# Low halves of the input projection's weights: subtracted by GpSimd, or by VectorE between its mixer steps

## The chip, the core and the metric

The kernel runs on one core of a Trainium2 chip. The metric is device time in microseconds (us). Five engines run their own instruction lists and meet only through semaphores: TensorE (PE in the rows; PEld are its weight loads), VectorE (DVE), ScalarE (ACT), GpSimd (POOL), and SyncE (SP), which here only issues DMAs.

## The reference, cut to what matters

One layer of a streaming encoder, for 512 new tokens of a prompt and 64 of a running stream (576 in all), width 2048:

```
h = rms(x) * ln1
parts = split(h @ w_in)                      # 2048 -> 6672, four mixers' head groups
ya = ssd(parts)      yb = hgrn2(parts)       # chunkwise recurrences
yc = fox(parts)      yd = rglru(parts)       # attention, gated recurrence
x = x + concat(ya, yb, yc, yd) @ w_out
x = x + (silu(rms(x) @ w_gate) * (rms(x) @ w_up)) @ w_down
```

All is computed to fp32 accuracy. The products run on rounded numbers, so each factor a is cut in two: `a_hi`, its rounded value, and `a_lo = a - a_hi`. A product is then `w_hi*x_hi + w_hi*x_lo + w_lo*x_hi`, three matmuls in place of one.

## The kernel before, in words

**Blocks and half blocks.** Phase 1 is the input projection, phase 2 the output projection, phase 3 the gated feed-forward net. In phase 1 the columns of `w_in` are taken in 53 blocks of 128 (`BLOCKS`; `N1 = 53`); block 0 holds the small gate columns. A block has 2048 rows, two half blocks of 8 row tiles. Half block v (0 to 105) belongs to block v // 2. One half block is 48 matmuls of 288 columns on TensorE.

**The way of a half block.** SyncE loads block n into `raw[n % 2]`, once the low parts of block n-2 are made (`sp.wait_ge(S["lo_done"], 2 * n - 2)`). ScalarE copies it into `w_hi[v % 4]` (`hi_half`), but not before TensorE has used half block v-4. Then one subtraction of 128x1024 makes `w_lo[v % 4]`; before, GpSimd does it in `lo_half` and counts `lo_done`. TensorE's `gemm_half` waits for `lo_done >= v + 1`. The 32 half blocks of `w_out` in phase 2 (106 to 137) pass through the same ring of four.

**The order of the work.** `plan_phase1` writes one list, `ORDER`, of tasks: `("half", n, h)` and `("stage", mixer, unit, step, u)`. PE, ACT and DVE each walk this one list and do their own share of a task. At a half task 2n+h TensorE multiplies it, ScalarE makes the high part of half block 2n+h+3, three ahead; DVE, before, does nothing there. The list begins: half 0, 1, 2, 3, step 0 of `small`, half 4 to 9, step 1 of `small`, step 0 of `ssd` unit 0, half 10, 11, 12, step 1 of `ssd`, half 13, and so on, one mixer step or two after most half blocks.

**The steps the prediction speaks of.** `small`, step 0, on DVE (L1793 to L1851) is a chain of some 40 instructions, each waiting for the one before: it evacuates block 0, then a logarithm as a series (`scalar_tensor_tensor` on 128x580, a reciprocal ahead of it), cumulative sums and decays. In it ScalarE makes one exponential. `ssd`, step 0, is four convolutions on DVE: two copies, one `tensor_scalar` and three `scalar_tensor_tensor` each. In `ssd` steps 4 to 7 DVE scales attention, in 6 and 8 it makes `sd_yv`. `hgrn` has eight steps with level-wise exponentials.

**GpSimd** besides makes constants: an identity and three masks early, and `level_mask` for `hgrn` with one memset and 14 `affine_select`s. Before, these stand between half blocks 13 and 21.

Helpers record many operations on one line: L1705 and L1713 are DVE's `tensor_tensor` and `scalar_tensor_tensor`, L1709 and L1710 its `tensor_scalar`, L1179 is ScalarE's activation, L713 GpSimd's subtraction, L761 a matmul.

Of the kernel before, what the change touches and what calls it, by code (L numbers as in the profile page):

```python
# [6 lines left out]
ALU = mybir.AluOpType  # L7
AX = mybir.AxisListType
F32 = mybir.dt.float32
# [19 lines left out]
LEVELS = 7  # L29
# [93 lines left out]
N1 = len(BLOCKS)  # L123
N2 = KT
# [137 lines left out]
def hybrid_layer(nc, a, o):  # L262
# [4 lines left out]
    with ctx:  # L267
# [212 lines left out]
        def raw_half(n_half):  # L480

            block, h = raw[(n_half // 2) % 2], n_half % 2
            src = block[:, h * 8 * P:(h + 1) * 8 * P].rearrange("p (k c) -> p k c", k=8)
            return src, *[w[n_half % RING][:, :].rearrange("p (k c) -> p k c", k=8) for w in (w_hi, w_lo)]
# [6 lines left out]
        S = {}  # L491
# [207 lines left out]
        @block.gpsimd  # L699
        def _(pool):  # L700
            own = Own(pool, "pool_step")
            own.step(pool.memset(ones[:, :], 1.0))
            own.step(pool.memset(const[:, :], 0.0))
            own.step(pool.memset(const[:, 0:1], EPS))
            own.mark(pool.affine_select(out=ident[:, :], in_=ones[:, :], compare_op=ALU.is_equal, fill=0.0, base=0,
                                        pattern=[[-1, P]], channel_multiplier=1), "ident_made")

            def lo_half(u):

                value, at = u if isinstance(u, tuple) else (u, u)  # L710
                pool.wait_ge(S["hi_done"], value + 1)
                src, hi, lo = raw_half(at)
                pool.tensor_tensor(lo, src, hi.bitcast(F32), ALU.subtract).then_inc(S["lo_done"], 1)  # L713

            lo_half(0)
            lo_half(1)
            lo_half(2)
            lo_half(3)

            pool.wait_ge(S["h_lo_made"], KT)  # L720
            pool.wait_ge(S["xt_spilled"], 64)
            lo_half(4)
            own.mark(pool.affine_select(out=tri[:, :], in_=ones[:, :], compare_op=ALU.is_ge, fill=0.0, base=0,
                                        pattern=[[1, P]], channel_multiplier=-1), "consts_made")
            own.step(pool.affine_select(out=ident_r[:, :], in_=ones[:, :], compare_op=ALU.is_equal, fill=0.0, base=0,
                                        pattern=[[-1, P]], channel_multiplier=1))
            own.step(pool.memset(block_ones[:, :], 0.0))
            own.step(pool.affine_select(out=maskneg[:, :], in_=block_ones[:, :], compare_op=ALU.is_ge, fill=NEG, base=0,
                                        pattern=[[-1, P]], channel_multiplier=1))
            own.step(pool.memset(block_ones[0:64, 0:64], 1.0))  # L730
            own.step(pool.memset(block_ones[64:P, 64:P], 1.0))
            lo_half(5)
            for u in range(6, 14):
                lo_half(u)
            own.step(pool.memset(level_mask[:, :, :], 1))
            for lv in range(LEVELS):
                lo_half(14 + lv)

                h = 1 << lv
                m = level_mask[:, lv, :].rearrange("p (c b j) -> p c b j", c=4, j=h)  # L740
                own.step(pool.affine_select(out=m, in_=m, compare_op=ALU.is_ge, fill=0.0, base=0,
                                            pattern=[[0, 4], [-2 * h, 64 // h], [0, h]], channel_multiplier=1))
                last = pool.affine_select(out=m, in_=m, compare_op=ALU.is_ge, fill=0.0, base=h - 1,
                                          pattern=[[0, 4], [2 * h, 64 // h], [0, h]], channel_multiplier=-1)
                if lv < LEVELS - 1:
                    own.step(last)
            own.mark(last, "consts_made")
            before = 2 * (N1 + N2)
            done = 14 + LEVELS
            whole = (before - done) // 4  # L750
            with pool.Fori(0, whole) as i:
                for j in range(4):
                    lo_half((i * 4 + (done + j), done + j))
            for u in range(done + whole * 4, before):
                lo_half(u)


        @block.tensor
        def _(pe):
# [278 lines left out]
            for task, after in zip(ORDER, ORDER[1:] + [("end",)]):  # L1038
                if task[0] == "half":
                    _, n, h = task  # L1040
                    middle = fox_middle(after)
                    if h == 0 and n >= 2:
                        pe.wait_ge(S["evac_done"], n - 1)
                    m = gemm_half(2 * n + h, 2 * n + h, h, pair[n % 2], 0 if n == 0 else None, middle)
                    m.then_inc(S["half_used"], 1)
                else:
                    _, kind, n, s, u = task
                    if kind == "fox" and s in FOX_STEPS and not middle:
                        fox_item(n, FOX_STEPS[s][0])
                    mixers[kind](n, s, u)  # L1050
                    middle = None
# [123 lines left out]
        def _(act):  # L1175
# [329 lines left out]
            for task, after in zip(ORDER, ORDER[1:] + [("end",)]):  # L1505
                if task[0] == "half":
                    _, n, h = task
                    middle = fox_middle(after)
                    hi_half(2 * n + h + 3, 2 * n + h + 3)
                    if (n, h) == (0, 0):  # L1510
                        load_small()
                    if (n, h) == (N1 - 1, 1):
                        split_y(range(12))
                    if middle:
                        fox_act_item(*middle)
                    if h == 1:
                        evacuate(n)
                else:
                    _, kind, n, s, u = task
                    if (kind, s) == ("ssd", 0) and u > 0:  # L1520
                        store_y(u - 1)
                    if kind == "fox" and s in FOX_STEPS and not middle:
                        fox_act_item(n, FOX_STEPS[s][0])
                    mixers[kind](n, s, u)
                    middle = None
# [174 lines left out]
        def _(dve):  # L1700
            own = Own(dve, "dve_step")
            V = nc.vector

            def tt(out, x, y, op):
                return V.tensor_tensor(out, x, y, op)  # L1705
# [31 lines left out]
            for c, (t_0, n) in enumerate(CHUNKS[:4]):  # L1737
                for q in range(4):
                    i = 4 * c + q
# [396 lines left out]
                                ALU.mult), "y_done")  # L2136

            mixers = {"small": small, "ssd": ssd, "hgrn": hgrn, "fox": fox, "lru": lru}
            for task in ORDER:
                if task[0] == "stage":  # L2140
                    _, kind, n, s, u = task
                    mixers[kind](n, s, u)


            def split_y(ks):
# [295 lines left out]
```

## Time and profile before

| | |
|---|---|
| time, median of 3 runs | 2698.66 us (2696.8 to 2702.49) |
| the profiled execution | 2696.0 us, its span 2694.3 us, mean granted clock 0.994 |
| phase 1, half blocks 0 to 105 | from 33 us to about 948 us of the span |
| GpSimd | 138 subtractions, 106 of them in phase 1 |

The span goes from the first to the last instruction; the execution's own time is 1.7 us longer. Idle time of an engine costs something only where TensorE waits for it.

### The profile page before, as it was taken

What the parts mean: (1) busy time and instruction counts of PE and PEld (TensorE: products, weight loads), DVE (VectorE), ACT (ScalarE), POOL (GpSimd) and SP (SyncE); (2) the same over time, 40 slices, a digit from 0 to 9 for tenths busy, and PEclk for the clock granted to TensorE, in tenths of its full rate; (3) what the DMA queues carried; (4) which work ended last, traced back from release to release, by engine and by line L of the source; (5) the groups of instructions that cost most, each with busy time, mean ns of one, the idle gap of its engine ahead of it and who ended that gap; (6) DMA issues with size and microseconds to landing.
All of it is one profiled execution on the core that took longest, in us unless ns stands there. A gap on an engine that the chain in (4) does not pass through costs nothing.

```text
span 2694.3 us, 45642 instructions
## 1 busy us (share of the span) xinstructions
PE 2630.0 (98%) x19315; PEld 2566.3 (95%) x19315; DVE 1690.9 (63%) x2319; ACT 1107.3 (41%) x1533; POOL 361.7 (13%) x167
## 2 busy tenths in 40 slices
PE   8999999999999999999999999999999989999998
PEld 8999999998888999989999999999999989999998
DVE  5835444421122653388777777777777766888787
ACT  5334555444334632254444444343434344333333
POOL 3443222222222333300000000000000000000000
PEclk9999999999999999999999999999999999999999
DMA  7322222222222364224444444444444474656443
GB/s 228 81 68 78 69 74 71 71 78 60 66 59 72 117 185 121 81 70 141 140 140 141 140 140 140 141 140 141 140 141 141 142 272 147 237 189 224 165 167 106
DMA packets 417333, 345.05 MB, mean 128 GB/s; under 512 B 15424, under 2 KB 395564, under 8 KB 416556
## 3 DMA queue, kind: packets, MB, share of 16 engines
q1 hardware_dynamic: 400500, 328.83, 40.3%
q10 hardware_dynamic: 16632, 13.31, 1.6%
q8 instruction: 154, 2.52, 0.4%
q14 instruction: 47, 0.39, 0.0%
HBM read 275.54 MB, written 66.58 MB: 127 GB/s over the span
## 4 chain that ended last, share of the span: by engine, by line
PE 53%; DVE 2%; DMA 1%; issue 1%; ACT 0%; SPq 0%; DVEq 0%; ACTq 0%
PE pair L761 53%; DMA f_raw<-in_w_down_dram 1%; DVE f_lo L1705 0%; DVE gx_hi L1705 0%; DVE s_buf L1705 0%; PE pair L1161 0%; DVE xq L1713 0%; DVE gx_th L1705 0%; DMA out_dram<-y_tok 0%; DVE xq L1705 0%; DVE glu_t L1705 0%; ACT f_hi L1179 0%; DVE acc L1705 0%; DVE glu_lo L1705 0%; DVE f_raw L1705 0%
## 5 line engine op out<-in xcount | busy, mean ns | idle before, releaser
L761 PE MATMUL pair<-gx_lo,f_hi 128*128 128x288 f32 x2520 | 545.2, 298 | 8.4 <-ACT pre L1179 4.4
L761 PE MATMUL pair<-gx_hi,f_hi 128*128 128x288 f32 x2424 | 520.3, 295 | 0.0
L1179 ACT ACTIVATE f_hi<-f_raw 128x1024 fp32r<-128x1024 f32 (+5 forms) x328 | 292.9, 894 | 531.8 <-PE pair L761 526.5
L761 PE MATMUL pair<-h_hi,w_hi 128*128 128x288 f32 x2208 | 489.2, 301 | 7.2 <-DVE h_lo L1705 2.7
L761 PE MATMUL pair<-h_hi,w_lo 128*128 128x288 f32 x2208 | 478.7, 296 | 0.0
L761 PE MATMUL pair<-h_lo,w_hi 128*128 128x288 f32 x2208 | 478.5, 296 | 0.0
L713 POOL TENSOR_TENSOR w_lo<-raw,w_hi 128x1024 fp32r<-128x1024 f32 x138 | 343.4, 2491 | 774.1 <-ACT w_hi L1179 773.4
L761 PEld LDWEIGHTS pair<-gx_lo,f_hi 128*128 128x128 f32 x2520 | 418.1, 189 | 9.0 <-ACT pre L1179 4.7
L761 PE MATMUL pair<-gx_lo,f_lo 128*128 128x288 f32 x1424 | 421.2, 296 | 0.0
L761 PEld LDWEIGHTS pair<-gx_hi,f_hi 128*128 128x128 f32 x2424 | 398.6, 188 | 0.0
L761 PE MATMUL pair<-dx_hi,f_hi 128*128 128x288 f32 x1232 | 367.7, 298 | 14.0 <-DVE f_lo L1705 9.1
L761 PEld LDWEIGHTS pair<-h_hi,w_hi 128*128 128x128 f32 x2208 | 357.5, 189 | 12.7 <-issue 7.7
L761 PE MATMUL pair<-dx_lo,f_hi 128*128 128x288 f32 x1232 | 365.2, 296 | 0.0
L761 PE MATMUL pair<-dx_hi,f_lo 128*128 128x288 f32 x1232 | 364.9, 296 | 0.0
L1705 DVE TENSOR_TENSOR f_lo<-f_raw,f_hi 128x1024 fp32r<-128x1024 f32 (+5 forms) x328 | 331.4, 1011 | 52.0 <-ACT f_hi L1179 51.8
L761 PEld LDWEIGHTS pair<-h_hi,w_lo 128*128 128x128 f32 x2208 | 358.2, 189 | 0.0
L761 PEld LDWEIGHTS pair<-h_lo,w_hi 128*128 128x128 f32 x2208 | 357.9, 189 | 0.1
L1179 ACT ACTIVATE f_hi<-s_buf 128x1024 fp32r<-128x1024 f32 (+5 forms) x243 | 216.7, 892 | 341.2 <-PE pair L761 334.6
L1705 DVE TENSOR_TENSOR f_lo<-s_buf,f_hi 128x1024 fp32r<-128x1024 f32 (+5 forms) x243 | 245.9, 1012 | 132.6 <-ACT f_hi L1179 131.3
L761 PE MATMUL pair<-gx_hi,f_lo 128*128 128x288 f32 x1048 | 308.1, 294 | 0.0
L761 PEld LDWEIGHTS pair<-gx_lo,f_lo 128*128 128x128 f32 x1424 | 270.6, 190 | 0.0
L761 PEld LDWEIGHTS pair<-dx_hi,f_hi 128*128 128x128 f32 x1232 | 233.4, 189 | 17.0 <-ACT acc L1179 7.0
(226 smaller groups left out, 2985.8 us busy)
## 6 DMA issues: line engine op xcount, KB each, us to landing
raw<-in_w_in_dram SPq DMA_DIRECT2D x52, 1024.0 KB, 5.7
f_raw<-in_w_gate_dram SPq DMA_DIRECT2D x44, 1024.0 KB, 5.7
f_raw<-in_w_up_dram SPq DMA_DIRECT2D x44, 1024.0 KB, 9.4
glu_spill<-glu_hi SPq DMA_DIRECT2D x22, 1008.0 KB, 3.8
glu_spill<-glu_lo SPq DMA_DIRECT2D x22, 1008.0 KB, 3.8
dx_hi<-glu_spill SPq DMA_DIRECT2D x22, 1008.0 KB, 7.1
dx_lo<-glu_spill SPq DMA_DIRECT2D x22, 1008.0 KB, 9.1
f_raw<-in_w_down_dram SPq DMA_DIRECT2D x28, 640.0 KB, 6.4
```

The lines of the kernel that those rows point to most:

```text
L713: pool.tensor_tensor(lo, src, hi.bitcast(F32), ALU.subtract).then_inc(S["lo_done"], 1)
L761: return nc.tensor.matmul(out, lhsT, rhs, start=start, stop=stop, **kw)
L1179: return nc.scalar.activation(out, in_, f, **kw)
L1705: return V.tensor_tensor(out, x, y, op)
```

## The change

From half block 5 on, and up to 105, DVE makes the low part, at the half task three ahead of the product: at task 2n+h it makes that of 2n+h+3, as ScalarE does with the high part. GpSimd keeps half blocks 0 to 4, then makes its masks without a break, waits until all 106 are counted, and makes those of `w_out`.

```diff
@@ GpSimd
-            lo_half(5)
-            for u in range(6, 14):
-                lo_half(u)
             own.step(pool.memset(level_mask[:, :, :], 1))
             for lv in range(LEVELS):
-                lo_half(14 + lv)
...
             own.mark(last, "consts_made")
-            before = 2 * (N1 + N2)
-            done = 14 + LEVELS
-            whole = (before - done) // 4
-            with pool.Fori(0, whole) as i:
-                for j in range(4):
-                    lo_half((i * 4 + (done + j), done + j))
-            for u in range(done + whole * 4, before):
-                lo_half(u)
+            pool.wait_ge(S["lo_done"], 2 * N1)
+            for n_half in range(2 * N1, 2 * (N1 + N2)):
+                lo_half(n_half)
@@ VectorE
+            def lo_half(n_half):
+                dve.wait_ge(S["hi_done"], n_half + 1)
+                if n_half == 5:
+                    dve.wait_ge(S["lo_done"], 5)
+                src, hi, lo = raw_half(n_half)
+                own.tell(tt(lo, src, hi.bitcast(F32), ALU.subtract), "lo_done")
+            own.count["lo_done"] = 5
             for task in ORDER:
                 if task[0] == "stage":
                     _, kind, n, s, u = task
                     mixers[kind](n, s, u)
+                elif 5 <= 2 * task[1] + task[2] + 3 < 2 * N1:
+                    lo_half(2 * task[1] + task[2] + 3)
```

VectorE, the end of step 0 of `small` (`cols` are its last small columns) and the beginning of its step 1 (`cum_t`), before:

```order
L1709 TENSOR_SCALAR cols<-scratch 128x4 [waits dve_step]
L1847 RECIPROCAL cols<-cols 128x4 [waits dve_step]
L1705 TENSOR_TENSOR cols<-cols 128x4 [waits dve_step] x2
L1710 TENSOR_SCALAR cols<-cols 128x4 [waits dve_step]
L1705 TENSOR_TENSOR cum_t<-scratch,cum_t 32x704 [waits sm_fox2,dve_step]
```

The same place in the changed kernel:

```order
L1700 TENSOR_SCALAR cols<-scratch 128x4 [waits dve_step]
L1838 RECIPROCAL cols<-cols 128x4 [waits dve_step]
L1696 TENSOR_TENSOR cols<-cols 128x4 [waits dve_step] x2
L1701 TENSOR_SCALAR cols<-cols 128x4 [waits dve_step]
L1696 TENSOR_TENSOR w_lo<-raw,w_hi 128x1024 [waits hi_done,dve_step]
L1696 TENSOR_TENSOR w_lo<-raw,w_hi 128x1024 [waits hi_done] x5
L1696 TENSOR_TENSOR cum_t<-scratch,cum_t 32x704 [waits sm_fox2]
```

Six subtractions, half blocks 7 to 12, have come in behind the chain; 5 and 6 stand ahead of it.

GpSimd after the early constants (`block_ones`), before:

```order
L730 MEMSET block_ones 64x64 [waits pool_step]
L731 MEMSET block_ones 64x64 [waits pool_step]
L713 TENSOR_TENSOR w_lo<-raw,w_hi 128x1024 [waits hi_done,pool_step]
L713 TENSOR_TENSOR w_lo<-raw,w_hi 128x1024 [waits hi_done] x8
L735 MEMSET level_mask 128x1792
L713 TENSOR_TENSOR w_lo<-raw,w_hi 128x1024 [waits hi_done,pool_step]
L741 AFFINE_SELECT level_mask<-level_mask 128x256
```

And in the changed kernel:

```order
L730 MEMSET block_ones 64x64 [waits pool_step]
L731 MEMSET block_ones 64x64 [waits pool_step]
L732 MEMSET level_mask 128x1792 [waits pool_step]
L736 AFFINE_SELECT level_mask<-level_mask 128x256 [waits pool_step]
L738 AFFINE_SELECT level_mask<-level_mask 128x256 [waits pool_step]
```

The masks have moved ahead by the time of nine subtractions, beside the chain of `small`.

VectorE at the end of the four convolutions of `ssd` unit 1, step 0, before (the last row is the beginning of step 1):

```order
L1789 COPY out_col<-part 128x3 x2
L1710 TENSOR_SCALAR scratch<-part,pcol 128x580
L1713 SCALAR_TENSOR_TENSOR scratch<-part,pcol,scratch 128x580 [waits dve_step] x3
L1875 TENSOR_TENSOR scratch<-pair,small_col 128x4x128 [waits sd_tr,sd_silu]
L1705 TENSOR_TENSOR scratch<-pair,small_col 64x128
```

And in the changed kernel:

```order
L1780 COPY out_col<-part 128x3 x2
L1701 TENSOR_SCALAR scratch<-part,pcol 128x580
L1704 SCALAR_TENSOR_TENSOR scratch<-part,pcol,scratch 128x580 [waits dve_step] x3
L1696 TENSOR_TENSOR w_lo<-raw,w_hi 128x1024 [waits hi_done] x3
L1866 TENSOR_TENSOR scratch<-pair,small_col 128x4x128 [waits sd_tr,sd_silu]
```

Three subtractions, half blocks 25 to 27, stand behind the convolutions and ahead of step 1.

## Rows read from the trace of the kernel before

**Rows 1.** The page, engines: busy us, share of the span, instructions.

```profile
PE 2630.0 (98%) x19315; PEld 2566.3 (95%) x19315; DVE 1690.9 (63%) x2319; ACT 1107.3 (41%) x1533; POOL 361.7 (13%) x167
```

**Rows 2.** Waits of PE, 30 to 960 us: total us, times, longest.

```profile
PE pair L792 <- ACT scratch L1179: 4.5, 2, 2.5
...
PE pair L761 <- DVE scratch L1705: 2.1, 2, 1.3
PE pair L792 <- ACT part L1179: 1.5, 1, 1.5
```

**Rows 3.** Timeline of ACT, 20 to 125 us: start, us, instruction, idle before, releaser.

```profile
63.24 0.69 ACT L1179 ACTIVATE scratch<-scratch 128x580 f32<-128x580 f32 x1
...
73.77 0.30 ACT L1179 ACTIVATE part<-const 128x3 f32<-128x3 f32 x2 [4.50 <-PE pair L761]
...
86.57 0.30 ACT L1179 ACTIVATE part<-const 128x3 f32<-128x3 f32 x2 [5.28 <-PE pair L761]
```

**Rows 4.** Groups of POOL by line: count, busy us, mean ns, idle before.

```profile
L713 POOL TENSOR_TENSOR w_lo<-raw,w_hi 128x1024 fp32r<-128x1024 f32 x138 | 343.4, 2491 | 774.1 <-ACT w_hi L1179 773.4
L741 POOL TENSOR_SCALAR_AFFINE_SELECT level_mask<-level_mask 128x256 int8<-128x256 int8 x7 | 8.3, 1185 | 0.0
L743 POOL TENSOR_SCALAR_AFFINE_SELECT level_mask<-level_mask 128x256 int8<-128x256 int8 x7 | 6.5, 922 | 0.5
```

**Rows 5.** A group of DVE, the same subtraction in phase 3.

```profile
L1705 DVE TENSOR_TENSOR f_lo<-f_raw,f_hi 128x1024 fp32r<-128x1024 f32 x176 | 214.2, 1218 | 19.1 <-ACT f_hi L1179 19.1
```

**Rows 6.** Timeline of DVE, 55 to 160 us, step 0 of small.

```profile
55.95 0.88 DVE L1710 TENSOR_SCALAR scratch<-pair,cols 128x576 f32<-128x576 f32 x1 [4.65 <-DMA ssm_d<-in_ssm_d_dram]
...
58.74 0.76 DVE L1713 SCALAR_TENSOR_TENSOR scratch<-scratch 128x580 f32<-128x580 f32 x1
...
64.03 1.18 DVE L1709 TENSOR_SCALAR scratch<-scratch 128x580 f32<-128x580 f32 x1 [2.70 <-ACT scratch L1179]
65.24 3.78 DVE L1808 RECIPROCAL scratch<-scratch 128x580 f32<-128x580 f32 x1
...
73.22 8.41 DVE L1713 SCALAR_TENSOR_TENSOR scratch<-scratch 128x580 f32<-128x580 f32 x8
...
98.65 0.17 DVE L1710 TENSOR_SCALAR cols<-cols 128x4 f32<-128x4 f32 x1
```

**Rows 7.** Timeline of POOL, 40 to 200 us.

```profile
55.84 2.40 POOL L713 TENSOR_TENSOR w_lo<-raw,w_hi 128x1024 fp32r<-128x1024 f32 x1 [7.29 <-ACT w_hi L1179]
...
65.55 2.39 POOL L713 TENSOR_TENSOR w_lo<-raw,w_hi 128x1024 fp32r<-128x1024 f32 x1 [0.66 <-ACT w_hi L1179]
...
94.17 2.78 POOL L713 TENSOR_TENSOR w_lo<-raw,w_hi 128x1024 fp32r<-128x1024 f32 x1 [3.14 <-ACT w_hi L1179]
...
115.42 2.65 POOL L741 TENSOR_SCALAR_AFFINE_SELECT level_mask<-level_mask 128x256 int8<-128x256 int8 x1
118.14 2.12 POOL L743 TENSOR_SCALAR_AFFINE_SELECT level_mask<-level_mask 128x256 int8<-128x256 int8 x1
```

**Rows 8.** Timeline of DVE: convolutions of ssd unit 0 and of unit 1.

```profile
113.25 7.07 DVE L1713 SCALAR_TENSOR_TENSOR scratch<-part,pcol,scratch 128x580 f32<-128x580 f32 x3
...
127.50 2.54 DVE L1713 SCALAR_TENSOR_TENSOR scratch<-part,pcol,scratch 128x580 f32<-128x580 f32 x3
...
211.87 0.24 DVE L1789 COPY out_col<-part 128x3 f32<-128x3 f32 x2
```

**Rows 9.** Timeline of PE at step 1 of ssd unit 1: start, us, instruction, idle before.

```profile
225.59 1.31 PE L792 MATMUL pair<-ident,part 128*128 128x128 f32 x10 [1.47 <-ACT part L1179]
```

**Rows 10.** PE, ten microseconds: us, busy, granted clock, DMA share, GB/s.

```profile
945.00:955.00 10.00, 7.29 (x44) 0.83 0.36 97
```

**Rows 11.** The page, DMA issues: count, KB each, us to landing.

```profile
raw<-in_w_in_dram SPq DMA_DIRECT2D x52, 1024.0 KB, 5.7
```

**Rows 12.** Timeline of ACT at step 2 of hgrn unit 0.

```profile
329.34 1.05 ACT L1179 ACTIVATE w_hi<-raw 128x1024 fp32r<-128x1024 f32 x1
```

**Rows 13.** Timeline of DVE at the same step.

```profile
328.08 0.81 DVE L1705 TENSOR_TENSOR scratch<-pair,ident 128x512 f32<-128x512 f32 x2 [0.69 <-PE pair L761]
```

## The prediction, made before the run

> **What bounds the kernel now.** I read the engines' shares first. TensorE is busy for 98% of the span, GpSimd for 13% [rows 1]; so nothing that GpSimd gives up is worth time by itself, and the question is only where TensorE waits. I read that next, for phase 1 alone [rows 2]. The waits that VectorE ends, or ScalarE right behind a VectorE step, add to 4.5 + 2.1 + 1.5 = 8.1 us: all that the change can win in phase 1, some 0.3% of the time. Nowhere in the mixers does TensorE wait for GpSimd's low parts. Then I looked for what stands on TensorE's clock between half blocks 3 and 10, because there DVE has its longest unbroken chain. ScalarE starts to evacuate blocks 2 and 3 at 73.77 and 86.57 us, each time when TensorE has finished the block [rows 3]: 12.80 us for two half blocks, 6.40 for one. So half block 7 runs from about 80.1 us.
>
> **What the change removes and adds.** GpSimd loses 101 subtractions of 2.49 us on average [rows 4]; VectorE gains 101 of about 1.2 us, by the same operation on the same shape in phase 3 [rows 5]. That is 121 us more of VectorE in some 900 us in which it has room, and none of it is on TensorE's path by its length. What counts is the place. VectorE runs its list in order, so a low part now waits behind the mixer step ahead of it, and everything behind it waits for ScalarE's high part.
>
> **The term that decides: half block 7.** Its low part stands behind the whole of step 0 of small, and TensorE has only half blocks 4, 5 and 6, 19.2 us, between. In the trace GpSimd made this low part at 65.55 us [rows 7], over 12 us ahead of its use; nobody noticed that VectorE's chain ended at 98.8 us [rows 6]. I work out when it ends now.
>
> - Start. VectorE begins the subtraction of half block 5 when GpSimd has done that of 4, at 55.84 + 2.40 = 58.2 us [rows 7]. Two subtractions: 60.6. The four instructions up to the absolute value took 59.50 - 55.95 = 3.55 us beside one GpSimd subtraction [rows 6, 7]; the masks now stand beside them, so I keep 3.55: 64.2. ScalarE's exponential takes 0.69 [rows 3] and a tenth for the signal: the long part starts at 65.0 instead of 64.03.
> - Length. From 64.03 to 98.82 it took 34.8 us [rows 6], but six GpSimd subtractions started in it, the first at 65.55 and the last at 94.17 [rows 7]. What one costs is seen in the eight series instructions: alone one takes 0.76 with a gap of 0.03, so eight take 6.3, and they took 8.41: 2.1 to 2.2 lost. The first of the six lies under the reciprocal, and neither is stretched (2.39 us is one of the shortest); the five others cost 5 x 2.2 = 11.0, and the opening instruction shows 1.18, 0.4 over a longer one. Bare length 34.8 - 11.4 = 23.4 us: 88.4.
> - Masks. They now run here, 14 selects that took 8.3 + 6.5 = 14.8 us [rows 4]. How far do they stop VectorE? At the convolutions three instructions took 7.07 us, which alone take 2.54 [rows 8]; 2.2 of the 4.5 lost is a subtraction, 2.3 belongs to two selects of 2.65 and 2.12 us [rows 7]: half of their time. Half of 14.8 is 7.4, less the 2.3 of the first two, which fall ahead of the chain, less about 2 under the reciprocal: 3.1. The chain ends at 91.5, the subtraction at 92.8 with its signal.
>
> TensorE waits 92.8 - 80.1 = **12.7 us** in front of half block 7. Bounds: with no cost of the masks and no later start, 64.0 + 23.4 + 1.3 = 88.7, a wait of 8.6; with all 14.8 us of the selects on the chain, 65.0 + 23.4 + 14.8 + 1.3 = 104.5, a wait of 24.4. I take 12.7 because the half is a measured share.
>
> The rows show selects and VectorE stopping each other for part of a select's recorded time. The Trainium skill ("SBUF — State Buffer", section "Who interferes with whom") says that a VectorE instruction with two SBUF inputs and a GpSimd instruction that reads SBUF exclude each other for the whole instruction. By this rule, if the recorded times were all the selects' own, 14.8 - 2.3 - 3.8 = 8.7 us would fall on the chain in place of 3.1, and the sum would be 5.6 us longer; the trace's half speaks for the shorter, since a recorded select holds its own waiting too.
>
> **The clock after the wait.** After an idle time of 2.7 us at half block 106, ten microseconds had a mean granted clock of 0.83 [rows 10]: 3.4 us at the lower level, 1.2 GHz, costing 1.7 us. I add **1.7** once; bounds 0 and 3.4.
>
> **What comes back.** Without GpSimd beside them VectorE's later steps are quicker. The 2.1 us of VectorE's own scratch [rows 2] are two waits, in both ssd units, that each end with an instruction stretched by a subtraction: both go. Of the 4.5 us, the 2.5 stand behind half block 9 and follow ScalarE's evacuation of block 4; they stay. The other 2.0 follow the convolutions of ssd unit 0, which three subtractions and four selects slowed: they go. The 1.5 us come back by 0.5 only: TensorE started ten transposes at 225.59 after that wait [rows 9]; without it they start at 224.1 and end by 225.4, and half block 25 follows. But the convolutions of unit 1 start at 211.87 [rows 8] and take, bare, four times 2.54 plus an estimated 0.8 for copies and scaling, to 225.2; the low part of half block 25 now stands behind them, done at 226.4: a new wait of 1.0. Together **4.6 us**; bounds 0 and 8.1.
>
> **What stays hidden.** Block 5's load waits for the low part of half block 7 and is issued at 92.8 instead of 68; it lands 5.7 us later [rows 11], at 98.5, and TensorE needs half block 10 after 7, 8 and 9, not before 112. SyncE's queue holds only the next such loads behind it. Low parts 8 to 12 follow directly on 7. In the lru steps and in phase 2 GpSimd or VectorE has every low part several us ahead, so those cost nothing; if that cover went, each would cost at most its 1.2.
>
> **Sum.** 12.7 + 1.7 - 4.6 = +9.8 us. Against the profiled execution's 2696.0 us this gives 2705.8. The median of the runs shown is 2698.66, 2.7 above it; I forecast from the median: **2708.5 us**.
>
> **The rivals.**
> *Freed VectorE pays it back.* The mechanism is GpSimd's hold on VectorE: if the masks cost the chain nothing and it starts on time, the wait is 8.6, and if the quicker steps end all 8.1 us of the waits [rows 2], the sum is +0.5 with the clock kept: 2699.2, no slower than before. It decides if the chain ends before about 88.5. For it speak the 2.2 us per subtraction [rows 6]; against it the 2.5 behind ScalarE's evacuation.
> *VectorE also waits for ScalarE's high parts.* In step 2 of hgrn the subtraction of half block 39 waits for a copy that ended at 329.34 + 1.05 = 330.4 [rows 12], so VectorE is free at 331.6 instead of 328.1 [rows 13], 3.5 later; without a subtraction beside its next instructions it wins 2.2 back. If the remaining 1.3 reach TensorE in all four units, the sum is 5.2 longer: +15.0, 2713.7. Against it: ScalarE is itself released sooner when VectorE's step before is quicker.
> *TensorE does not wait at half block 7*, because most of the 23.4 us were not the chain's own, and it ends by 78.8: then only the 4.6 come back, 2694.1. Nothing in the rows supports this; the order of VectorE's list speaks against it.
>
> **How the numbers follow.** A measurement can tell about 0.2%, 5.4 us, from no change. Forecast 0.62, with its own range +4 to +16; payback 0.14; waits for high parts 0.19; no wait 0.05. Of the forecast's 0.62 about 0.03 lies under +5.4. Slower: 0.59 + 0.19 = 0.78; same 0.03 + 0.14 = 0.17; faster 0.05. The range leaves out the no-wait case and the far ends of the bounds: 2702 to 2717.
>
> **What would show it.** In the changed trace TensorE's longest wait of phase 1 stands at about 80 us, ended by VectorE's w_lo, 9 to 18 us long; the reciprocal starts near 65 to 67 and the last small instruction ends at 88 to 95; the mask selects run between 60 and 80; the granted clock dips once behind the wait; VectorE's scratch no longer ends a wait of TensorE in ssd. The prediction is wrong if TensorE passes 80 us without a wait over 5 us, or if hgrn or fox show new waits that add to more than 4 us.

## The result, and the profile after

The changed kernel took 2711.63 us (median of 5 runs, 2709.59 to 2713.48), the one before 2699.89 in the same measurement (5 runs, 2696.8 to 2702.49): a ratio of 1.0044, interval 1.0029 to 1.0058. It is slower by 11.7 us, where +9.8 was forecast, and the time lies in the predicted range of 2702 to 2717. The profiled execution of after took 2711.63 us and that of before 2696.0, so the two profiles differ by 15.6 and not by 11.7. I therefore take the pieces from single places of phase 1, where the two traces can be laid side by side. Two later runs of the kernel before and two of experiment 3 were slow ones (3180 to 8860 us), and every median and ratio here leaves them out.

The engines of the changed kernel (busy us, share of the span, instructions):

```profile
PE 2635.9 (97%) x19315; PEld 2571.7 (95%) x19315; DVE 1741.4 (64%) x2420; ACT 1107.3 (41%) x1533; POOL 113.9 (4%) x66
```

Against [rows 1], 101 instructions have left GpSimd and come to VectorE. GpSimd loses 247.8 us, VectorE gains only 50.5: the 101 subtractions add some 123 us there, and VectorE's other instructions became shorter by the difference, some 70. That is engine time, and TensorE was not waiting for most of it. What it did wait for is in the next view, its waits from 30 to 980 us (total us, times, longest):

```profile
PE pair L752 <- DVE w_lo L1696: 13.9, 2, 13.2
PE pair L752 <- ACT scratch L1170: 6.2, 7, 1.5
PE pair L752 <- DVE h_lo L1696: 2.7, 1, 2.7
PE pair L783 <- ACT scratch L1170: 2.5, 1, 2.5
PE pair L752 <- DVE h_lo L1704: 2.3, 2, 1.4
PE pair L752 <- DVE scratch L1701: 0.7, 1, 0.7
```

Of [rows 2] the 2.1 us behind VectorE's scratch and the 1.5 behind ScalarE's part are gone, and of the 4.5 only the 2.5 is left. In their place stands one wait of 13.2 us for a low part that GpSimd used to make. It ends where half block 7 begins on TensorE. The timeline of VectorE (start, us, instruction, idle before, releaser) shows what the low part stands behind:

```profile
58.19 2.45 DVE L1696 TENSOR_TENSOR w_lo<-raw,w_hi 128x1024 fp32r<-128x1024 f32 x2 [7.07 <-POOL w_lo L713]
60.56 0.87 DVE L1701 TENSOR_SCALAR scratch<-pair,cols 128x576 f32<-128x576 f32 x1
...
66.70 1.46 DVE L1700 TENSOR_SCALAR scratch<-scratch 128x580 f32<-128x580 f32 x1 [0.51 <-ACT scratch L1170]
68.20 3.78 DVE L1799 RECIPROCAL scratch<-scratch 128x580 f32<-128x580 f32 x1
...
74.89 7.11 DVE L1704 SCALAR_TENSOR_TENSOR scratch<-scratch 128x580 f32<-128x580 f32 x8
...
92.68 0.17 DVE L1701 TENSOR_SCALAR cols<-cols 128x4 f32<-128x4 f32 x1
92.89 3.50 DVE L1696 TENSOR_TENSOR w_lo<-raw,w_hi 128x1024 fp32r<-128x1024 f32 x3
```

The chain of [rows 6] is 26.2 us long here (66.70 to 92.85) and was 34.8 before: VectorE is quicker, as meant. But nobody waited for its end before, and now TensorE does. Four rows of TensorE's timeline (at 103.24 half block 8 begins) and three stretches of its windows (us, busy, granted clock, DMA share, GB/s) show the price:

```profile
61.48 0.53 PE L752 MATMUL pair<-h_hi,w_hi 128*128 128x288 f32 x2 [0.72 <-DVE scratch L1701]
...
94.17 0.85 PE L752 MATMUL pair<-h_hi,w_hi 128*128 128x288 f32 x2 [13.24 <-DVE w_lo L1696]
...
103.24 0.42 PE L752 MATMUL pair<-h_hi,w_hi 128*128 128x288 f32 x2
...
241.26 0.53 PE L752 MATMUL pair<-h_hi,w_hi 128*128 128x288 f32 x2 [0.70 <-DVE w_lo L1696]
```

```profile
80.00:100.00 20.00, 6.76 (x31) 0.57 0.26 68
100.00:116.00 16.00, 16.00 (x122) 1.00 0.45 113
116.00:126.00 10.00, 7.47 (x44) 0.83 0.09 15
```

The row at 94.17 shows a pair of matmuls in 0.85 us; at 241.26 a pair of the same shape takes 0.53. A mean clock of 0.57 over 20 us is 17 us at the lower level, 1.2 GHz, which is half of the full clock: the clock fell during the wait and came back some 6 us after TensorE had resumed. Before, it was 1.00 in all three stretches; the first of them:

```profile
80.00:100.00 20.00, 19.33 (x145) 1.00 0.39 104
```

A second fall, 0.83 over ten microseconds, stands near 120 us, behind the 2.5 us wait; it turns out below not to belong to the change.

### The profile page after: what moved, and what is told of

Same layout as the page of the kernel before. It is cut to its first block, busy times and chain, and to the rows that moved or that the text cites. A ratio compares the mean times of both kernels' runs of the same rounds, so it can differ in the third digit from the quotient of the medians.

```text
span 2709.9 us, 45468 instructions
## 1 busy us (share of the span) xinstructions
PE 2635.9 (97%) x19315; PEld 2571.7 (95%) x19315; DVE 1741.4 (64%) x2420; ACT 1107.3 (41%) x1533; POOL 113.9 (4%) x66
## 4 chain that ended last, share of the span: by engine, by line
PE 53%; DVE 2%; DMA 1%; issue 1%; ACT 0%; SPq 0%; ACTq 0%; DVEq 0%
PE pair L752 53%; DMA f_raw<-in_w_down_dram 1%; DVE f_lo L1696 0%; DVE gx_hi L1696 0%; PE pair L1152 0%; DVE s_buf L1696 0%; DVE xq L1704 0%; DVE gx_th L1696 0%; DMA out_dram<-y_tok 0%; DVE acc L1696 0%; ACT f_hi L1170 0%; DVE xq L1696 0%; DVE glu_t L1696 0%; DVE glu_lo L1696 0%; DVE gx_lo L1696 0%
## 5 line engine op out<-in xcount | busy, mean ns | idle before, releaser
L1170 ACT ACTIVATE w_hi<-raw 128x1024 fp32r<-128x1024 f32 x138 | 144.9, 1053 | 222.8 <-PE pair L752 138.5
```

The lines of the kernel that those rows point to most:

```text
L1170: return nc.scalar.activation(out, in_, f, **kw)
```

## The experiments

The theory under test: the loss is half block 7's low part, which stands in VectorE's list behind a chain that ends after its use, and the clock that the wait costs on top. The rivals: the engine itself (a subtraction is worse on VectorE than on GpSimd), the mask selects beside the chain, or something in the later units.

**1. Low parts 5 to 12 back on GpSimd, 13 and later on VectorE.**

```diff
@@ GpSimd
+            for u in range(5, 13):
+                lo_half(u)
             own.step(pool.memset(level_mask[:, :, :], 1))
...
@@ VectorE
-                if n_half == 5:
-                    dve.wait_ge(S["lo_done"], 5)
+                if n_half == 13:
+                    dve.wait_ge(S["lo_done"], 13)
...
-            own.count["lo_done"] = 5
+            own.count["lo_done"] = 13
...
-                elif 5 <= 2 * task[1] + task[2] + 3 < 2 * N1:
+                elif 13 <= 2 * task[1] + task[2] + 3 < 2 * N1:
```

> GpSimd keeps half blocks 5 to 12 as well, VectorE takes 13 to 105. Theory (only the place behind the chain of small costs): TensorE passes 80 us without a wait, no clock dip there, and the 5 us that came back in ssd stay: 2695 us, 2692 to 2697.5. Rival (93 subtractions in VectorE's list cost by themselves, through its waits for high parts): slower than before, 2704 us or more.

Measured: 2695.12 us, ratio 0.9986 (0.9977 to 0.9994). Eight of the 101 low parts, with the masks behind them again, turn +11.7 us into -4.2. The waits of TensorE from 30 to 980 us in this kernel:

```profile
PE pair L754 <- ACT scratch L1172: 6.2, 7, 1.5
PE pair L754 <- DVE h_lo L1698: 2.7, 1, 2.7
PE pair L785 <- ACT scratch L1172: 2.5, 1, 2.5
PE pair L754 <- DVE h_lo L1706: 2.3, 2, 1.4
PE pair L754 <- DVE w_lo L1698: 0.7, 1, 0.7
```

The 13.2 and the 0.7 behind VectorE's scratch are gone; all others stand as in after. So the loss is at the front, and the rest of the change is a gain.

**2. The masks later: GpSimd makes them when the low part of half block 7 is done.**

```diff
+            pool.wait_ge(S["lo_done"], 8)
             own.step(pool.memset(level_mask[:, :, :], 1))
```

> The changed kernel with GpSimd's level masks held back until low part 7 is made. Theory: the masks stopped VectorE for about 3 us in the chain and 2 us ahead of it, so the wait at half block 7 falls from 13.2 to about 8 us and the time from 2711.6 to 2706 us. Rival (the chain is that long by itself): the wait stays above 11.5 us, 2710 us or more.

Measured: 2707.21 us, ratio 1.0031 (1.0019 to 1.0042), 4.4 less than after by the medians. The two intervals overlap, so the size is better read from the trace, where the wait at half block 7 is 8.7 us:

```profile
PE pair L753 <- DVE w_lo L1697: 9.4, 2, 8.7
```

The same stretch of VectorE's timeline, now with nothing of GpSimd beside it:

```profile
64.95 0.46 DVE L1701 TENSOR_SCALAR scratch<-scratch 128x580 f32<-128x580 f32 x1 [1.66 <-ACT scratch L1171]
...
71.35 6.36 DVE L1705 SCALAR_TENSOR_TENSOR scratch<-scratch 128x580 f32<-128x580 f32 x8
...
88.40 0.17 DVE L1702 TENSOR_SCALAR cols<-cols 128x4 f32<-128x4 f32 x1
```

The bare chain is 88.57 - 64.95 = 23.6 us. In after it is 26.2: the masks cost 2.5 in it, and 1.75 ahead of it (66.70 against 64.95). This trace runs 0.28 us later ahead of the chain (low part 5 starts at 58.47 against 58.19), so the 1.75 is rather 2.0, and the two together are the 4.6 us by which the wait is shorter. TensorE still waits 8.7 us, so the masks are a third of the wait and not its cause.

**3. The place alone, on VectorE: low parts 7, 8 and 9 within the chain.**

```diff
                     own.step(tt(sm_s2, sm_s, sm_s, ALU.mult))
+                    lo_half(7)
+                    lo_half(8)
                     own.step(ts(sm_t, sm_s2, 1.0 / 17))
...
                     own.step(stt(sm_t, sm_t, 1.0, sm_s, ALU.add, ALU.mult))
+                    lo_half(9)
...
-                elif 5 <= 2 * task[1] + task[2] + 3 < 2 * N1:
+                elif 5 <= 2 * task[1] + task[2] + 3 < 2 * N1 and 2 * task[1] + task[2] + 3 not in (7, 8, 9):
```

> The changed kernel, VectorE makes 7, 8 and 9 inside the chain of small instead of behind it. Theory (place): no wait at half block 7, the 0.7 us at half block 4 stays, 2696 us, 2693 to 2699. Rival (VectorE is the wrong engine, wherever): 2706 us or more.

Measured: 2695.61 us, ratio 0.9988 (0.9978 to 0.9997). All 101 subtractions are VectorE's, as in after, and the kernel is 3.7 us quicker than before by the medians. In its trace the first two of the three stand ahead of the series:

```profile
74.34 2.87 DVE L1696 TENSOR_TENSOR w_lo<-raw,w_hi 128x1024 fp32r<-128x1024 f32 x2
```

They are done at 77.2, ahead of half block 7 at 81.0. The chain itself ends later than in after, at 96.7, and TensorE does not wait for it. Its waits of TensorE hold no long one for w_lo any more:

```profile
PE pair L752 <- DVE w_lo L1696: 0.7, 1, 0.7
PE pair L752 <- DVE scratch L1701: 0.3, 1, 0.3
```

The wait at half block 4, expected to stay at 0.7, is 0.3 here: half block 3 itself runs half a microsecond late in this profile, for a reason that experiment 7 comes to.

**4. The place alone, on GpSimd: the kernel before, its low part 7 held until the chain's last scan.**

```diff
+                if u == 7:
+                    pool.wait_ge(S["sm_fox"], 1)
```

> The kernel before, no subtraction on VectorE, but GpSimd's of half block 7 waits for the end of the chain of small. Theory (place, not engine): the chain is bare and ends at about 87, GpSimd's 2.4 us behind it, TensorE waits 8 to 9 us at half block 7 and loses 2 to 4 us of clock: 2711 to 2713 us. Rival (what slows the changed kernel is VectorE's work): 2700 us, as before.

Measured: 2712.9 us, ratio 1.0045 (1.0032 to 1.0058): with low part 7 late, and those behind it in GpSimd's list with it, the kernel before becomes as slow as the changed one. GpSimd is released at 87.31, a few small instructions ahead of the chain's end. The first of its waits of TensorE:

```profile
PE pair L763 <- POOL w_lo L713: 9.4, 1, 9.4
```

And its rows of VectorE, which are a cleaner measure of what one subtraction costs beside the chain than those of before:

```profile
64.23 1.09 DVE L1711 TENSOR_SCALAR scratch<-scratch 128x580 f32<-128x580 f32 x1 [2.70 <-ACT scratch L1181]
...
71.25 6.34 DVE L1715 SCALAR_TENSOR_TENSOR scratch<-scratch 128x580 f32<-128x580 f32 x8
```

Eight series instructions take 6.34 without a subtraction beside them and 8.41 with one [rows 6]: 2.1 us, as the prediction took it. Experiments 3 and 4 together settle the engine against the place: VectorE at a good place gains, GpSimd at the bad place loses.

**5. What GpSimd's hold on VectorE is worth at most: the kernel before, the subtractions of half blocks 5 to 105 over 8 of their 1024 columns.**

```diff
+                if 5 <= at < 2 * N1:
+                    src, hi, lo = src[:, 0:1, 0:8], hi[:, 0:1, 0:8], lo[:, 0:1, 0:8]
...
-            whole = (before - done) // 4
-            with pool.Fori(0, whole) as i:
-                for j in range(4):
-                    lo_half((i * 4 + (done + j), done + j))
-            for u in range(done + whole * 4, before):
+            for u in range(done, before):
                 lo_half(u)
```

The loop over the later half blocks is written out, so that `at` is the half block's own number.

> The kernel before, but GpSimd's subtractions of half blocks 5 to 105 do 8 of 1024 columns, so most of those low parts are stale: it leaves out that work on both engines. Theory: this is all that GpSimd's hold on VectorE is worth, the waits of ssd go (2.1 + 0.9 + 1.5 + 1.2 = 5.7 us): 2693.7 us, 2691 to 2696. Rival (the hold reaches further, for instance into hgrn, where no wait of TensorE names it): 2688 us or less.

Measured: 2694.74 us, ratio 0.9981 (0.9972 to 0.999). Its waits:

```profile
PE pair L759 <- ACT scratch L1177: 6.3, 7, 1.5
PE pair L759 <- DVE h_lo L1703: 2.7, 1, 2.7
PE pair L790 <- ACT scratch L1177: 2.5, 1, 2.5
PE pair L759 <- DVE h_lo L1711: 0.4, 1, 0.4
PE pair L790 <- DVE y_out L1711: 0.2, 1, 0.2
```

The 2.1, the 2.0 and the 1.5 of [rows 2] are gone, the 2.5 stays. The row of 0.4 for `h_lo` is 2.3 before; it stands in half block 0, where no low part has changed, and has nothing to do with the edit (see experiment 7). The masks still run beside the convolutions of ssd unit 0 here. So some 5.4 us is about what can be had by taking these subtractions off GpSimd, and a version that is to win cannot pay 13 for it.

**6. Experiment 1, and the low part of half block 25 made between the convolutions of ssd unit 1.**

```diff
                         own.tell(conv(sd_cw[j], x, R_SCW + tile, 8, pcol[:, R_SCB + tile:R_SCB + tile + 1]), "sd_conv")
+                        if (g, j) == (1, 2):
+                            lo_half(25)
...
-                elif 13 <= 2 * task[1] + task[2] + 3 < 2 * N1:
+                elif 13 <= 2 * task[1] + task[2] + 3 < 2 * N1 and 2 * task[1] + task[2] + 3 != 25:
```

These are its differences from experiment 1.

> As the run with GpSimd up to half block 12, and VectorE makes low part 25 after the second of the four convolutions of ssd unit 1 instead of behind the fourth. Theory: the wait of 0.7 us in front of half block 25 goes, no other comes: 0.7 us under that run, 2694.4 us by 2695.1, which the timing can hardly tell, so the trace decides. Rival: the later convolutions are late for TensorE and a wait of about 1 us stands at step 2 of that unit.

Measured: 2694.49 us, ratio 0.998 (0.9972 to 0.9989). Its waits of TensorE:

```profile
PE pair L754 <- ACT scratch L1172: 6.2, 7, 1.5
PE pair L754 <- DVE h_lo L1698: 2.7, 1, 2.7
PE pair L785 <- ACT scratch L1172: 2.5, 1, 2.5
PE pair L754 <- DVE h_lo L1706: 0.2, 1, 0.2
```

No wait for a low part is left, and it beats both kernels: 5.6 us under the one before, measured beside it, which is the 5.4 of experiment 5 again. Its time does not separate it from experiment 1 (2695.12, intervals that overlap); the row of 0.7 us for w_lo that is gone does. The row of `h_lo`, 2.3 in experiment 1 and 0.2 here, has again nothing to do with the edit.

**7. The clock apart from the wait: after, with 90 matmuls into an unused tile in front of half block 7.**

```diff
+                    if (n, h) == (3, 1):
+                        pe.wait_ge(S["xt_copied"], 16)
+                        pe.wait_ge(S["xt_copied4"], 4)
+                        for _ in range(90):
+                            mm(pair[2][:, 0:HT], h_hi[:, 0, 0:P], h_hi[:, 0, 0:HT])
```

> The changed kernel, TensorE runs 90 matmuls into an unused bank ahead of half block 7, 12.0 of the 13.4 us that it would wait. Theory: the fall of the clock is a cost of its own, 2.7 us at half block 7: no fall there, 2709 us, 2707 to 2710 (2707.5 if the second fall at half block 10 goes too). Rival (the clock falls anyway, or the loss is in the wait alone): 2711.6 us.

Measured: 2708.43 us, ratio 1.0033 (1.002 to 1.0045), 3.2 less than after by the medians. These two intervals overlap as well, so the rows decide. The same three windows, and the beginnings of half blocks 7 and 8:

```profile
80.00:100.00 20.00, 18.59 (x141) 1.00 0.25 64
100.00:116.00 16.00, 13.93 (x105) 1.00 0.47 119
116.00:126.00 10.00, 9.54 (x71) 1.00 0.09 15
```

```profile
94.48 0.52 PE L752 MATMUL pair<-h_hi,w_hi 128*128 128x288 f32 x2 [1.41 <-DVE w_lo L1701]
...
100.97 0.42 PE L752 MATMUL pair<-h_hi,w_hi 128*128 128x288 f32 x2
```

The low part comes no sooner (half block 7 starts at 94.48 instead of 94.17), and the clock stays at 1.00. Half block 7 takes 6.5 us (94.48 to 100.97) where it took 9.1 in after. So the fall at the long wait is a cost of its own beside the wait, 2.6 us.

I first counted the fall near 120 us to it as well, since it goes here too. The other profiles speak against that. The 2.5 us wait ahead of it stands in every one of these kernels, and a fall follows it in experiment 1, where TensorE has no long wait and the 2.5 us end at 101.78. Ten microseconds of that kernel:

```profile
100.00:110.00 10.00, 8.22 (x50) 0.83 0.09 15
```

It stands there in the profiles of experiments 2 to 6 as well, and is absent in those of before and of this experiment. With one profile of each kernel this does not yet tell chance from the kernel. A fall near 31 us does. From 26 to 42 us the granted clock is 1.00 in before and 0.79 in experiments 4 and 5, which do the same work as before up to 58 us; it is 1.00 in after and 0.79 in experiments 3 and 7, which do the same work as after up to there. So a fall can come and go where no edit reaches. This one makes half block 3 late by no more than about half a microsecond, because TensorE otherwise waits 2.3 us for `h_lo` in half block 0; that is the row that is shorter or missing in experiments 3 to 7.

## Why the prediction was right, step by step

**The place was the right term, and its size too.** 12.7 us forecast, 13.24 measured. The working behind it was less exact than the sum, and its errors partly cancelled. The start was forecast at 65.0 and came at 66.70: I left the four opening instructions at the 3.55 us that they took beside a subtraction, and beside the memset and the first two selects they were slower. The working takes 2.3 us for these two selects off the chain, as falling ahead of it, and gives the start no more than the subtraction's share. Without the masks, in experiment 2, the start is 64.95, so they account for all of the 1.7. The bare length, 23.4 by subtracting 2.2 for each GpSimd instruction, measured 23.6 in experiment 2. The masks within the chain were 3.1 in the forecast and 2.5 in the runs. Start late by 1.7 and masks lighter by 0.6: the chain ended at 92.85 instead of 91.5. Half block 7 could itself have begun only at 80.93, 0.8 later than forecast, which brings the wait back to 13.24. Of the signs named, two did not come as written: the reciprocal started at 68.20, outside 65 to 67, and a second dip of the clock followed the first.

The selects hold VectorE for part of their recorded time, and the runs bear that out: 2.5 us lost in the chain. That a recorded select holds its own waiting shows in one of 128x128 (`ident_r`): 0.31 us before, and 1.19 in after, where VectorE's subtractions of half blocks 5 and 6 run beside it. The rule of the Trainium skill weighed there ("SBUF — State Buffer", section "Who interferes with whom"), taken over the whole recorded time, gave 8.7; the measurement speaks against reading a recorded select so. The 8.7 takes off only the half, 2.3, of what the first two selects were recorded with; with all of it, 4.8, the sum is 6.2, which is still more than twice the measured 2.5.

**The clock term was mis-sized.** I took 1.7 from one dip at half block 106, after an idle time of 2.7 us. After the long wait the lower level lasted past the resume: half block 7 took 9.1 us (94.17 to 103.24) instead of the 6.4 of [rows 3], so 2.7 lost; filling the wait saved 2.6 there, and 3.2 by the medians. All are within the bounds of 0 to 3.4, and the step that failed is that a row behind a 2.7 us gap was carried to a 13 us gap without asking how late the clock comes back.

**What comes back was right.** The 2.1, 2.0 and the 1.5 of [rows 2] went, the 2.5 stayed, and behind the convolutions of unit 1 a new wait for w_lo appeared as forecast: 0.70 where 1.0 was worked out. By the shifts of half block starts about 4.9 us came back (2.15 at half block 14, 0.9 at 19, 0.7 at 25, 1.2 at 31) against 4.6.

**One place was missed.** At 60.56 the first instruction of the small step, VectorE's evacuation of block 0, stands behind low parts 5 and 6, where it started at 55.95 before [rows 6]. TensorE needs the tile that this instruction empties for half block 4 and waited 0.72 us; half block 4 started 0.97 late, counted from half block 3. I had moved the chain's start by those two subtractions and had not asked who else waits for its first instruction.

**The rivals.** That VectorE pays it back fell: it pays 5 us, and the wait is 13. That TensorE does not wait fell with the row at 94.17. That VectorE waits for ScalarE's high parts in hgrn fell as well: the wait exists (0.87 us, ended by w_hi, in step 2 of hgrn unit 0, at 341.54 us), but of TensorE's waits from 30 to 980 us only those at half blocks 7 and 25, both ahead of hgrn, name a low part. Half block 31 starts 13.4 us late against before and half block 105 13.2, so on balance nothing was lost between them.

**The sum.** By places it is 13.24 + 2.7 + 0.97 - 4.9 = 12.0 us, and the medians differ by 11.7, with an interval of 7.8 to 15.7. The last half block of phase 1 is 13.25 late in the profiles: that holds, beside these, some 1.5 of the second fall (half block 10 took 8.0 us instead of 6.5), which the profiled execution of before did not have. The other 2.4 of the 15.6 between the two profiles arise behind phase 1; I did not follow them, since one execution of each does not tell them from chance. Against the forecast the wait is 0.5 longer, the clock 1.0, half block 4 adds 1.0, and 0.3 more comes back: 2.2 above +9.8.

## What to carry to other kernels

When a small instruction moves to another engine, its price is not its length but what stands ahead of it in that engine's list: put the time at which that work ends beside the time of its use, for each place, and the one or two places where the list is too long carry the whole result (here 8 of 101 moved instructions, 16 us). Do the same for the first instruction that is pushed back, which may have a reader of its own. Then keep the gain and mend the place: helper instructions put inside the long chain cost TensorE nothing here, because it did not wait for the chain's end.

## What the runs showed of the hardware

Three things I had not expected. First, the clock after a long idle time: TensorE stood still for 13.2 us, and the granted clock stayed at the lower level for 17 us, 6 of them with TensorE at work again; the wait of 9.4 us in experiment 4 brought 10.2 us. Beside the 0.57 above, these windows show it, the first of experiment 2, the second of experiment 4 (9.0 us of its 10.2; the other 1.2 are in the six microseconds behind, at 0.90):

```profile
80.00:100.00 20.00, 11.33 (x72) 0.74 0.42 105
```

```profile
76.00:94.00 18.00, 8.63 (x51) 0.75 0.18 51
```

Second, a fall can stand at one place in one profile and be absent in the next, near 31 us with the same work ahead of it, and behind the 2.5 us wait, where it costs some 1.5 us: a clock dip in a single profile is not yet a trait of the kernel. Third, not every VectorE instruction is held by GpSimd: the reciprocal takes 3.78 us with a subtraction beside it, with selects beside it and alone, while eight series instructions go from 6.34 to 8.41 beside one subtraction and to 7.11 beside selects.
